# Retention and gated-MLP block: constants made on GpSimd, and the modulation weights issued without a hold

## The chip, the cores and the metric

The kernel runs on the 8 cores of one Trainium2 chip. Each core takes one batch element and there is no exchange between cores. The metric is the device time in microseconds of the slowest core. An execution is a few parts in a thousand steady.

## What is computed

Per batch element there are 2048 tokens and 256 context tokens of width 1024. Cut to what matters here:

```python
sh, sc, gt = split(silu(c) @ w_mod + b_mod, 3)          # modulation, from a 1024x3072 matrix
hx = rms_norm(x, norm_g) * (1 + sc) + sh                # the same for the context rows
lg = log_sigmoid(ret_decay)                             # one log decay per head, two directions
dmat = where(diff >= 0, exp(lg * diff), 0)              # 128x128, diff = row - column index
k_decay = exp(lg * (C - 1 - idx)); q_decay = exp(lg * (idx + 1))
q, k, v, z_a, u, v_g, z_b, g_a, g_b = split(hx @ w_in)
y_a = group_norm(retention both ways(q, k, v)) * silu(z_a)
y_b = gelu(u) * (ws @ layer_norm(gelu(v_g)) + bs) * silu(z_b)
x = x + gt * ((sigmoid(g_a) * (y_a @ w_proj_a) + sigmoid(g_b) * (y_b @ w_proj_b)) @ w_out)
return rms_norm(x, final_norm_g)
```

All matrix products run in bf16; the inputs are float32 in memory.

## The kernel before

The program is written by hand, engine by engine, with semaphores (`ev`), so the order of the calls is the order of the queues. It has a start (the rows of x are normed, transposed and modulated into `hxT`, and head 0's q and k are made), then four heads of retention, then the MLP branch, the merge and the output product.

The start is what the change touches:

- **Loads.** SP (`sp_start`) issues `cT`, `colv`, `ropec`, eight tiles of x (`sp_x`, 128 rows of 1024 float32, 0.52 MB each, into `xs`), then `cmat` and `rowA`. The next eight tiles of x wait for the sixth modulation product (`mod_mm[5]`). GpSimd (`pool_start`) issues the loads that convert float32 to bf16: `ident`, two pieces of head 0's weights (`wh`), and the twelve pieces of the modulation matrix (`wm`, of which 0 to 7 are needed in the start). Each such piece is 1.05 MB read and 0.52 MB written. Between `wm` 0 and `wm` 1 GpSimd waits until x tile 5 has landed. The two engines issue to two queues: the page calls SP's q1 hardware_dynamic and GpSimd's q0 software_dynamic. Both are served by the same 16 DMA engines.
- **Statistics.** For tile t ScalarE squares and sums the row (L822), takes Ln and Exp (L825, L828), and VectorE scales it into `xb` (L1139).
- **Modulation step kt, eight times.** TensorE multiplies `wm[kt]` with silu(c) (`pe_mod`, L354 with 2 columns); VectorE makes `acol`, `bcol` (`dve_ab`); TensorE transposes the kt-th 128 columns of all eight `xb` tiles into one PSUM bank (`pe_xtk`, L385); VectorE (even kt, L1161) or ScalarE (odd kt, L833) writes `hxT[kt]`; TensorE adds the kt-th term of three q and k products (`pe_first`, L445, six matmuls). The bank is single, so the transposes of kt+1 wait for `hxT[kt]`. The transposes of kt = 0 need all eight tiles of x.
- **Decays.** Between its parts of those steps ScalarE makes the decay tables of the four heads from `cmat` (the index differences and two masks) and `rowA` (`act_decays`, L862 to L873).
- Tiles 8 to 17 follow with `act_stat`, `dve_xb` and the transposes of L415 (`pe_xtr`).

Of the kernel before, what the change touches and what calls it, by code (L numbers as in the profile page):

```python
# [19 lines left out]
LN16 = float(np.log(1.0 / 16.0))  # L20
# [33 lines left out]
def build():  # L54
    nc = bass.Bass("TRN2", target_bir_lowering=False)

    def dram_in(name, shape):
        return nc.dram_tensor(name, list(shape), F32, kind="ExternalInput").ap()
# [2 lines left out]
    ctx_d = dram_in("ctx", [NCTX, D])  # L61
    cT_d = dram_in("cT", [128, 8, 2])
    wm_d = dram_in("wm", [12, 128, 2, 8, 128])
    colv_d = dram_in("colv", [128, 64])
    rowA_d = dram_in("rowA", [1, 264])
    fg_d = dram_in("fg", [1, D])
    lnb_d = dram_in("lnb", [1, D])
    bs_d = dram_in("bs", [1, 8 * 128])
    cmat_d = dram_in("cmat", [128, 4, 128])
    ropec_d = dram_in("ropec", [128, 2, 64])  # L70
    ident_d = dram_in("ident", [128, 128])
    wsT_d = dram_in("wsT", [128, 8, 128])
# [26 lines left out]
    ident = m.take("ident", [128, 128], BF16)  # L99
# [4 lines left out]
    qdec = m.take("qdec", [128, H, 2, 128], F32)  # L104
# [41 lines left out]
    tmp8 = m.take("tmp8", [128, 2, 8], F32)  # L146
    ss = m.take("ss", [128, 20], F32)
    lss = m.take("lss", [128, 20], F32)
    rstd = m.take("rstd", [128, 20], F32)
    rowA = m.take("rowA", [128, 264], F32)  # L150
    m = Cursor(nc, ring_at + 2 * 8192)
    cmat = m.take("cmat", [128, 4, 128], F32)
    tmpE = m.take("tmpE", [128, H, 2, 128], F32)
    m = Cursor(nc, misc_at)
# [78 lines left out]
    def ev(name, keys, step=1):  # L233
        return Ev(nc, name, list(keys), step)
# [4 lines left out]

    d_cT = ev("d_cT", [0], 16)  # L240
    d_colv = ev("d_colv", [0], 16)
    d_dec = ev("d_dec", range(2), 16)
    d_ident = ev("d_ident", [0], 16)
    d_xs = [ev(f"d_xs{i}", [t for t in tiles if t % 8 == i], 16) for i in range(8)]
    d_wm = [ev(f"d_wm{j}", [j], 16) for j in range(12)]
    d_wh = [ev(f"d_wh{s}", heads, 16) for s in range(4)]
# [131 lines left out]
    def pe_xtk(pe, kt):  # L378

        if kt == 0:  # L380
            pe.wait_ge(d_ident.sem, d_ident[0])
        for t in range(8):
            if kt == 0:
                pe.wait_ge(xb_done.sem, xb_done[t])
            last = pe.transpose(psb(6)[:, t * 128:(t + 1) * 128], xb[t][:, kt * 128:(kt + 1) * 128], ident[:])  # L385
        last.then_inc(xtk_done.sem, 1)
# [463 lines left out]

    def act_lg(act):
        act.wait_ge(d_colv.sem, d_colv[0])
        act.wait_ge(d_dec.sem, d_dec[1])
        act.activation(out=tmp8[:, 0, :], in_=rowA[:, 0:8], func=AF.Exp, scale=-1.0).then_inc(t8_done.sem, 1)
        act.wait_ge(t8_done.sem, t8_done[0])
        act.activation(out=tmp8[:, 1, :], in_=tmp8[:, 0, :], func=AF.Ln, bias=1.0).then_inc(t8_done.sem, 1)

    def act_decays(act, h):

        if h == 0:  # L860
            act.wait_ge(lg_done.sem, lg_done[0])
            act.activation(out=gC[:], in_=lg[:], func=AF.Exp, scale=float(C))  # L862
        lf = lg[:, h:h + 1]
        lb = lg[:, 4 + h:5 + h]
        act.activation(out=tmpE[:, h, 0, :], in_=cmat[:, 0, :], func=AF.Exp, scale=lf)
        act.activation(out=tmpE[:, h, 1, :], in_=cmat[:, 1, :], func=AF.Exp, scale=lb)
        act.activation(out=qdec[:, h, 0, :], in_=rowA[:, 8:136], func=AF.Exp, scale=lf, bias=LN16)
        act.activation(out=qdec[:, h, 1, :], in_=rowA[:, 136:264], func=AF.Exp, scale=lb, bias=LN16)
        act.activation(out=kdec[:, h:h + 1], in_=colv[:, 48:49], func=AF.Exp, scale=lf)
        act.activation(out=kdec[:, 4 + h:5 + h], in_=colv[:, 49:50], func=AF.Exp, scale=lb)  # L870
        for j in range(2):
            act.activation(out=cdec[:, j, h:h + 1], in_=colv[:, 50 + j:51 + j], func=AF.Exp, scale=lf)
            last = act.activation(out=cdec[:, j, 4 + h:5 + h], in_=colv[:, 52 + j:53 + j], func=AF.Exp, scale=lb)  # L873
        last.then_inc(dec_done.sem, 1)
# [632 lines left out]
    def pool_norm(pool, c):  # L1507
# [4 lines left out]
        if c >= 4:  # L1512
# [7 lines left out]
        pool.tensor_scalar(out=gnm[:, o4:o4 + 1], in0=gmv[:, o4, 0:1], scalar1=grs[:, o4:o4 + 1], scalar2=-1.0,  # L1520
                           op0=ALU.mult, op1=ALU.mult).then_inc(gnm_done.sem, 1)

    def pool_start(pool):
        pool.dma_start(out=ident[:], in_=ident_d).then_inc(d_ident.sem, 16)
        pool_wh(pool, 0, 1)
        pool_wh(pool, 0, 0)
        pool_wm(pool, 0)
        pool.memset(ss[:], 0.0).then_inc(ss_set.sem, 1)
        pool.memset(mhalf[:], -0.5).then_inc(mhalf_set.sem, 1)
        pool.wait_ge(d_xs[5].sem, d_xs[5][5])  # L1530
        for j in range(1, 8):
# [12 lines left out]
        pool_wm(pool, 10)
        pool_wm(pool, 11)
# [109 lines left out]
    def sp_start(sp):  # L1655
        sp.dma_start(out=cT[:], in_=cT_d).then_inc(d_cT.sem, 16)
        sp.dma_start(out=colv[:], in_=colv_d).then_inc(d_colv.sem, 16)
        sp.dma_start(out=ropec[:], in_=ropec_d).then_inc(d_rope.sem, 16)
        for t in range(8):
            sp_x(sp, t)  # L1660
        sp.dma_start(out=cmat[:], in_=cmat_d).then_inc(d_dec.sem, 16)
        sp.dma_start(out=rowA[:], in_=rowA_d.partition_broadcast(128)).then_inc(d_dec.sem, 16)
        sp.wait_ge(mod_mm.sem, mod_mm[5])
        for t in range(8, 18):
            sp_x(sp, t)
        for b in blocks:
            sp_ktr(sp, 0, b)
# [88 lines left out]
def _host_consts():  # L1756
    f32 = np.float32
    n = np.arange(N)
    r = (n // 64).astype(f32)
    col = (n % 64).astype(f32)  # L1760
    quarter = 64
    inv = np.power(f32(10000.0), -np.arange(quarter, dtype=f32) / f32(quarter)).astype(f32)
    ang = np.concatenate([r[None, :] * inv[:, None], col[None, :] * inv[:, None]], axis=0).astype(f32)
    rope = np.stack([np.cos(ang), np.sin(ang)], axis=1).astype(f32)
    ropec = np.zeros((128, 2, 64), f32)
    ropec[0:64, :, 0:32] = rope[0:64, :, ::64]
    ropec[64:128] = rope[64:128, :, 0:64]
    j = np.arange(128, dtype=f32)[:, None]
    i = np.arange(128, dtype=f32)[None, :]
    diffF = np.maximum(i - j, 0)  # L1770
    diffB = np.maximum(j - i, 0)
    maskF = (i >= j).astype(f32) / 16.0
    maskB = (j > i).astype(f32) / 16.0
    cmat = np.stack([diffF, diffB, maskF, maskB], axis=1).astype(f32)
    return ropec, cmat


def _prepare(inputs):
    f32 = np.float32
    g = {k: np.asarray(v, dtype=f32) for k, v in inputs.items()}  # L1780
    w_in = g["w_in"][0]
    ropec, cmat = _host_consts()
    shared = {}
    wmod = _kt_layout(g["w_mod"][0]).reshape(128, 8, 24, 128)
    pairs = [(8 + j, j) for j in range(8)] + [(16 + 2 * j, 17 + 2 * j) for j in range(4)]
    shared["wm"] = np.ascontiguousarray(np.stack([np.stack([wmod[:, :, a], wmod[:, :, b]], axis=1) for a, b in pairs]))
    colv = np.zeros((128, 64), f32)
# [12 lines left out]
    rowA = np.zeros((1, 264), f32)  # L1800
    rowA[0, 0:4] = g["ret_decay_fwd"][0]
    rowA[0, 4:8] = g["ret_decay_bwd"][0]
    rowA[0, 8:136] = np.arange(128, dtype=f32) + 1.0
    rowA[0, 136:264] = 128.0 - np.arange(128, dtype=f32)
    shared["rowA"] = rowA
# [39 lines left out]
```

## Time and profile before

| | |
|---|---|
| time, median of 3 runs | 832.39 us (832.27 to 833.63) |
| the profiled execution | 833.32 us, its span on the slowest core (core 4) 832.3 us |
| spans of the cores | 827.4 to 832.3 us |
| busy share of the span | PE 94%, DVE 53%, ACT 50%, POOL 39% |
| granted TensorE clock | 0.997 to 0.999 of full |
| DMA | 72.08 MB written by the engines' queues, 87 GB/s mean |

PE is the matmul part of TensorE, DVE VectorE, ACT ScalarE, POOL GpSimd. In rows of waits and of the timeline, "[x <-Y]" says that the engine stood idle x us before and that Y ended it.

### The profile page before, as it was taken

The numbers are of one execution on the slowest core, as the hardware profiler recorded it, in microseconds if no ns is written. First come the engines' busy times: TensorE is split into PE (matmuls) and PEld (weight loads), VectorE is DVE, ScalarE is ACT, GpSimd is POOL, SyncE is SP. The second block draws the span as 40 slices with busy tenths as digits, with TensorE's granted clock in tenths as the row PEclk, the third lists the DMA queues.
The fourth block names the chain that finished last, engine by engine and source line by source line (L and its number), as shares of the span: only waits on it lengthen the run. The fifth ranks groups of instructions, "written<-read, shape, count | busy, mean of one in ns | idle before, by whom it ended". The sixth has DMA issues, their size and how long they took to land.

```text
span 832.3 us, 14840 instructions; the slowest of 8 cores (827.4 to 832.3 us)
## 1 busy us (share of the span) xinstructions
PE 778.5 (94%) x4586; PEld 428.1 (51%) x4672; DVE 441.9 (53%) x749; ACT 412.5 (50%) x886; POOL 325.8 (39%) x409
## 2 busy tenths in 40 slices
PE   0388999999999999999999999999999999999997
PEld 0246656765766667655544544444444444444443
DVE  0337857787887879754525458871111111111576
ACT  6577577668667776876546552231111111111444
POOL 1215525842863567166523246654333322211000
PEclk9999999999999999999999999999999999999999
DMA  8999472215214312651072131000433222210585
GB/s 163 222 216 209 83 122 52 40 33 109 40 27 88 66 27 52 115 102 27 14 154 53 52 66 37 1 26 26 102 77 78 77 48 51 50 51 1 190 296 222
DMA packets 50220, 72.08 MB, mean 87 GB/s; under 512 B 36448, under 2 KB 36832, under 8 KB 48736
## 3 DMA queue, kind: packets, MB, share of 16 engines
q0 software_dynamic: 5904, 29.66, 20.8%
q1 hardware_dynamic: 44096, 41.21, 17.3%
q8 instruction: 40, 0.66, 0.3%
q14 instruction: 36, 0.29, 0.1%
q10 hardware_dynamic: 144, 0.26, 0.1%
HBM read 84.00 MB, written 8.39 MB: 111 GB/s over the span
## 4 chain that ended last, share of the span: by engine, by line
PE 80%; DMA 6%; DVE 4%; ACT 4%; issue 3%; POOL 2%; SPq 1%; ACTq 0%; DVEq 0%; POOLq 0%
PE ps L354 54%; PE ps L524 10%; PE ps L665 7%; PE ps L567 5%; DMA sb_xs<-x 4%; DMA sb_wm<-wm 2%; POOL sb_szb L1609 2%; PE ps L631 2%; DVE sb_ybA L1430 2%; PE ps L584 1%; PE ps L466 1%; ACT sb_szb L1090 1%; ACT sb_junk L822 1%; DVE sb_ybB L1430 1%; SPq L1635 0%
## 5 line engine op out<-in xcount | busy, mean ns | idle before, releaser
L354 PE MATMUL ps<-sb_hxT,sb_w4s 128*128 128x512 bf16 x502 | 114.9, 379 | 0.6
L1437 DVE TENSOR_TENSOR sb_sga<-ps,sb_sga 128x512 f32<-128x512 f32 x32 | 22.1, 692 | 174.5 <-ACT sb_sgb L1100 174.5
L1099 ACT ACTIVATE sb_sga<-ps 128x512 f32<-128x512 f32 x32 | 19.1, 597 | 178.2 <-PE ps L354 178.2
L1619 POOL TENSOR_TENSOR sb_mT<-sb_sga,sb_sgb 128x512 bf16<-128x512 f32 x32 | 40.4, 1261 | 154.7 <-DVE sb_sgb L1438 154.7
L524 PE MATMUL ps<-sb_hxT,sb_wh 128*128 128x512 bf16 x361 | 86.6, 379 | 0.8
L354 PEld LDWEIGHTS ps<-sb_hxT,sb_w4s 128*128 128x128 bf16 x512 | 50.0, 98 | 60.4 <-issue 0.2
L1501 POOL TENSOR_TENSOR sb_qfb<-sb_q,sb_qdec 128x256 bf16<-128x256 bf16 x64 | 43.0, 671 | 80.1 <-DVE sb_kS L1230 58.8
L1487 POOL TENSOR_TENSOR sb_k<-sb_rtmp 128x512 bf16<-128x512 f32 x32 | 41.3, 1311 | 72.1 <-DVE sb_rtmp L1192 72.1
L354 PE MATMUL ps<-sb_wh,sb_hxT 128*128 128x256 bf16 x512 | 62.5, 277 | 0.4
L567 PE MATMUL ps<-sb_hxT,sb_wh 128*128 128x512 bf16 x246 | 62.2, 379 | 0.5
L354 PE MATMUL ps<-sb_hxT,sb_wZ 128*128 128x512 bf16 x248 | 59.7, 379 | 1.7 <-ACT sb_szb L1090 0.4
L354 PE MATMUL ps<-sb_yaT,sb_w4s 128*128 128x512 bf16 x251 | 60.0, 379 | 0.3
L1254 DVE SCALAR_TENSOR_TENSOR sb_S<-sb_S,sb_gC,ps 128x512 f32<-128x512 f32 x60 | 44.6, 744 | 25.0 <-PE ps L631 24.4
L665 PE MATMUL ps<-sb_hxT,sb_wU 128*128 128x512 bf16 x248 | 57.4, 379 | 0.4
L524 PEld LDWEIGHTS ps<-sb_hxT,sb_wh 128*128 128x128 bf16 x384 | 37.6, 98 | 36.3
L1241 DVE SCALAR_TENSOR_TENSOR sb_S<-sb_S,sb_gC,ps 128x512 f32<-128x512 f32 x60 | 44.8, 747 | 21.5 <-PE ps L584 11.2
L354 PEld LDWEIGHTS ps<-sb_wh,sb_hxT 128*128 128x128 bf16 x512 | 50.8, 99 | 9.7
L354 PE MATMUL ps<-sb_wV,sb_hxT 128*128 128x512 bf16 x251 | 55.2, 379 | 0.3
L354 PE MATMUL ps<-sb_woutb,sb_mT 128*128 128x512 bf16 x250 | 55.1, 379 | 0.3
L904 ACT ACTIVATE sb_Tb<-sb_S 128x512 bf16<-128x512 f32 x64 | 39.6, 628 | 13.2 <-DVE sb_S L1241 8.9
L1191 DVE TENSOR_TENSOR sb_rtmp<-ps,sb_rope 128x512 f32<-128x512 f32 x64 | 43.8, 684 | 4.4 <-PE ps L445 2.2
L927 ACT ACTIVATE sb_Sf<-sb_S 128x512 bf16<-128x512 f32 x64 | 39.9, 624 | 11.6 <-DVE sb_S L1254 11.5
(162 smaller groups left out, 1433.5 us busy)
## 6 DMA issues: line engine op xcount, KB each, us to landing
sb_xs<-x SPq DMA_DIRECT2D x32, 512.0 KB, 8.9
sb_wh<-wh POOLq DMA_DIRECT2D x16, 512.0 KB, 9.4
sb_w4s<-w POOLq DMA_DIRECT2D x8, 1024.0 KB, 8.7
y<-sb_xs SPq DMA_DIRECT2D x15, 512.0 KB, 3.3
sb_wm<-wm POOLq DMA_DIRECT2D x12, 512.0 KB, 12.0
sb_wst<-wout SPq DMA_DIRECT2D x8, 512.0 KB, 4.0
sb_wU<-wB POOLq DMA_DIRECT2D x1, 2048.0 KB, 15.7
sb_wV<-wB POOLq DMA_DIRECT2D x1, 2048.0 KB, 15.0
```

Source lines behind the costliest of these rows:

```text
L354: last = pe.matmul(out, l, r, start=(i == 0), stop=(i == len(pairs) - 1))
L524: last = pe.matmul(ps[bank][:], wh[:, w, kt, half * 128:(half + 1) * 128], hxT[:, kt, b * 512:(b + 1) * 512], start=(kt == 0), stop=(kt == 7))
L567: last = pe.matmul(ps[zn % 4][:], wh[:, 3, kt, dt * 128:(dt + 1) * 128], hxT[:, kt, tb * 512:(tb + 1) * 512], start=(kt == 0), stop=(kt == 7))
L665: last = pe.matmul(ps[n % 4][:], wU[:, kt, g * 128:(g + 1) * 128], hxT[:, kt, tb * 512:(tb + 1) * 512], start=(kt == 0), stop=(kt == 7))
L904: act.activation(out=Tb[:, c, :, :], in_=S32[:, 1, cur, :, :], func=AF.Copy).then_inc(tb_done.sem, 1)
L927: act.activation(out=Sf[c % 2][:], in_=S32[:, 0, c % 2, :, :], func=AF.Copy).then_inc(sf_done.sem, 1)
L1191: dve.tensor_tensor(out=rt[:, 0, :], in0=ps[bank][:], in1=(cs, sn)[f], op=ALU.mult)
L1241: dve.scalar_tensor_tensor(out=S32[:, 1, 1 - cur, :, :], in0=S32[:, 1, cur, :, :], scalar=gC[:, 4 + h:5 + h], in1=ps[6 + (c + 1) % 2][:].r ...
L1254: dve.scalar_tensor_tensor(out=S32[:, 0, 1 - cur, :, :], in0=S32[:, 0, cur, :, :], scalar=gC[:, h:h + 1], in1=ps[6][:].rearrange("p (a b) ...
L1487: pool.tensor_tensor(out=dst[:, f, :], in0=rt[:, 0, :], in1=rt[:, 1, :], op=(ALU.subtract, ALU.add)[f]).then_inc(rope_add.sem, 1)
L1501: pool.tensor_tensor(out=qfb[c % 3][:, 0, :, :], in0=q, in1=qdec[:, h, 0, :].unsqueeze(1).broadcast_to([128, 2, 128]), op=ALU.mult)
L1619: pool.tensor_tensor(out=mT[:, dtile, tb * 512:(tb + 1) * 512], in0=sga[n % 2][:], in1=sgb[n % 2][:], op=ALU.add).then_inc(m_done.sem, 1)
```

## The change

`ident`, `cmat` and the position rows of `rowA` are no longer loaded. GpSimd makes them with three index patterns (`iota`) and five comparisons or maxima, in the place where it waited for x tile 5; the wait is gone. The eight decay logits move into eight new columns of `colv`. ScalarE and TensorE wait for GpSimd's semaphores (`cst_set`, `ident_set`) in place of the loads' semaphores.

```diff
-    d_dec = ev("d_dec", range(2), 16)
-    d_ident = ev("d_ident", [0], 16)
+    dif_set = ev("dif_set", [0])
+    ident_set = ev("ident_set", [0])
+    cst_set = ev("cst_set", [0])
...
     def pe_xtk(pe, kt):
 
         if kt == 0:
-            pe.wait_ge(d_ident.sem, d_ident[0])
+            pe.wait_ge(ident_set.sem, ident_set[0])
...
     def act_lg(act):
         act.wait_ge(d_colv.sem, d_colv[0])
-        act.wait_ge(d_dec.sem, d_dec[1])
-        act.activation(out=tmp8[:, 0, :], in_=rowA[:, 0:8], func=AF.Exp, scale=-1.0).then_inc(t8_done.sem, 1)
+        act.activation(out=tmp8[:, 0, :], in_=colv[:, 64:72], func=AF.Exp, scale=-1.0).then_inc(t8_done.sem, 1)
...
         if h == 0:
+            act.wait_ge(cst_set.sem, cst_set[0])
             act.wait_ge(lg_done.sem, lg_done[0])
...
+    def pool_consts(pool):
+
+        dif = tmpE[:, 0, 0, :]
+        pool.iota(dif, pattern=[[1, 128]], base=0, channel_multiplier=-1,
+                  allow_small_or_imprecise_dtypes=True).then_inc(dif_set.sem, 1)
+        pool.iota(steps[:, 0, :], pattern=[[1, 128]], base=1, channel_multiplier=0,
+                  allow_small_or_imprecise_dtypes=True)
+        pool.iota(steps[:, 1, :], pattern=[[-1, 128]], base=128, channel_multiplier=0,
+                  allow_small_or_imprecise_dtypes=True)
+        pool.wait_ge(dif_set.sem, dif_set[0])
+        pool.tensor_scalar(out=ident[:], in0=dif, scalar1=0.0, scalar2=None,
+                           op0=ALU.is_equal).then_inc(ident_set.sem, 1)
+        pool.tensor_scalar(out=cmat[:, 0, :], in0=dif, scalar1=0.0, scalar2=None, op0=ALU.max)
+        pool.tensor_scalar(out=cmat[:, 1, :], in0=dif, scalar1=-1.0, scalar2=0.0, op0=ALU.mult, op1=ALU.max)
+        pool.tensor_scalar(out=cmat[:, 2, :], in0=dif, scalar1=0.0, scalar2=1.0 / 16.0, op0=ALU.is_ge, op1=ALU.mult)
+        pool.tensor_scalar(out=cmat[:, 3, :], in0=dif, scalar1=0.0, scalar2=1.0 / 16.0, op0=ALU.is_lt,
+                           op1=ALU.mult).then_inc(cst_set.sem, 1)
+
     def pool_start(pool):
-        pool.dma_start(out=ident[:], in_=ident_d).then_inc(d_ident.sem, 16)
         pool_wh(pool, 0, 1)
         pool_wh(pool, 0, 0)
         pool_wm(pool, 0)
         pool.memset(ss[:], 0.0).then_inc(ss_set.sem, 1)
         pool.memset(mhalf[:], -0.5).then_inc(mhalf_set.sem, 1)
-        pool.wait_ge(d_xs[5].sem, d_xs[5][5])
+        pool_consts(pool)
         for j in range(1, 8):
             pool_wm(pool, j)
...
         for t in range(8):
             sp_x(sp, t)
-        sp.dma_start(out=cmat[:], in_=cmat_d).then_inc(d_dec.sem, 16)
-        sp.dma_start(out=rowA[:], in_=rowA_d.partition_broadcast(128)).then_inc(d_dec.sem, 16)
         sp.wait_ge(mod_mm.sem, mod_mm[5])
```

GpSimd's queue from its second part of the start on, before (`d_xs5` is the semaphore of x tile 5, `sb_wm` the modulation pieces, `sb_wh` the weights of head 0):

```order
L1524 DMA sb_ident<-ident 128x128 [waits barrier_Pool_Activation_PE_DVE_SP_gather]
L1470 DMA sb_wh<-wh 128x2048 x2
L1477 DMA sb_wm<-wm 128x2048
L1528 MEMSET sb_ss 128x20
L1529 MEMSET sb_mhalf 128x1
L1477 DMA sb_wm<-wm 128x2048 [waits d_xs5]
L1477 DMA sb_wm<-wm 128x2048 x6
L1470 DMA sb_wh<-wh 128x2048
```

The same place of GpSimd's queue with the change:

```order
L1469 DMA sb_wh<-wh 128x2048 [waits barrier_Pool_Activation_PE_DVE_SP_gather]
L1469 DMA sb_wh<-wh 128x2048
L1476 DMA sb_wm<-wm 128x2048
L1544 MEMSET sb_ss 128x20
L1545 MEMSET sb_mhalf 128x1
L1525 IOTA sb_tmpE 128x128
L1527 IOTA sb_steps 128x128
L1529 IOTA sb_steps 128x128
L1532 TENSOR_SCALAR sb_ident<-sb_tmpE 128x128 [waits dif_set]
L1534 TENSOR_SCALAR sb_cmat<-sb_tmpE 128x128
L1537 TENSOR_SCALAR sb_cmat<-sb_tmpE 128x128
L1476 DMA sb_wm<-wm 128x2048 x7
```

The load of `ident` is gone from the head, eight computing instructions stand where the wait was (two more like L1534 stand between the last two), and the seven modulation pieces follow with no wait for x.

SP's queue at the same time, before:

```order
L1635 DMA sb_xs<-x 128x1024 x8
L1661 DMA sb_cmat<-cmat 128x512
L1662 DMA sb_rowA<-rowA 128x264
L1635 DMA sb_xs<-x 128x1024 [waits mod_mm,xb_done]
L1635 DMA sb_xs<-x 128x1024 [waits xb_done] x7
```

And with the change:

```order
L1651 DMA sb_xs<-x 128x1024 x8
L1651 DMA sb_xs<-x 128x1024 [waits mod_mm,xb_done]
L1651 DMA sb_xs<-x 128x1024 [waits xb_done] x7
L1651 DMA sb_xs<-ctx 128x1024 [waits xb_done] x2
```

Only the two loads behind the eight tiles of x are gone; the wait for `mod_mm` stands where it stood. The orders of TensorE, VectorE and ScalarE are unchanged.

## Rows read from the trace of the kernel before

**Rows 1.** The page: PE's busy time, and the chain that ended last, by engine.

```profile
PE 778.5 (94%) x4586; PEld 428.1 (51%) x4672; DVE 441.9 (53%) x749; ACT 412.5 (50%) x886; POOL 325.8 (39%) x409
...
PE 80%; DMA 6%; DVE 4%; ACT 4%; issue 3%; POOL 2%; SPq 1%; ACTq 0%; DVEq 0%; POOLq 0%
```

**Rows 2.** Busy time by stretch: length, PE, PEld, DVE, ACT, POOL, clock, DMA.

```profile
106.00:832.00 726.00, 714.02 (x4028) 386.23 (x4104) 392.60 (x655) 344.32 (x728) 293.62 (x369) 1.00 0.32 73
```

**Rows 3.** The chain in order of time, 0 to 80 us: start, duration, what.

```profile
5.89 21.18 DMA sb_xs<-x
...
30.25 19.50 DMA sb_wm<-wm
...
51.11 10.97 DMA sb_xs<-x
```

**Rows 4.** DMA issues at 2.45, 3.4, 7.4, 27.6 us: KB, us to landing.

```profile
sb_xs<-x SPq DMA_DIRECT2D x1, 512.0 KB, 9.9
...
sb_wm<-wm POOLq DMA_DIRECT2D x1, 512.0 KB, 18.6
sb_xs<-x SPq DMA_DIRECT2D x1, 512.0 KB, 18.6
...
sb_xs<-x SPq DMA_DIRECT2D x1, 512.0 KB, 22.6
...
sb_wm<-wm POOLq DMA_DIRECT2D x1, 512.0 KB, 8.7
```

**Rows 5.** Queues in 8:14, then 22:27, then 40:44: packets, MB written, share.

```profile
q0 software_dynamic: 164, 0.61, 71.6%
q1 hardware_dynamic: 160, 0.59, 29.8%
...
q1 hardware_dynamic: 443, 1.60, 103.4%
...
q0 software_dynamic: 188, 0.67, 101.0%
```

**Rows 6.** Timeline, 20 to 37 us: start, duration, engine, line, what.

```profile
22.41 0.37 PE L385 MATMUL ps<-sb_ident,sb_xb 128*128 128x128 bf16 x2
...
27.61 4.36 POOL L1477 DMA_DIRECT2D sb_wm<-wm  x7 [23.60 <-DMA sb_xs<-x]
...
30.88 1.06 ACT L822 ACTIVATE sb_junk<-sb_xs 128x1024 bf16<-128x1024 f32 x1
...
33.62 0.26 PE L385 MATMUL ps<-sb_ident,sb_xb 128*128 128x128 bf16 x1 [1.36 <-DVE sb_xb L1139]
...
34.06 0.81 DVE L1161 TENSOR_SCALAR sb_hxT<-ps,sb_acol,sb_bcol 128x1024 bf16<-128x1024 bf16 x1 [0.33 <-PE ps L385]
...
36.54 0.57 PE L354 MATMUL ps<-sb_sc,sb_wm 128*128 128x2 bf16 x16 [2.66 <-DMA sb_wm<-wm]
```

**Rows 7.** Timeline, 43 to 58 us: the modulation steps.

```profile
43.10 0.38 ACT L865 ACTIVATE sb_tmpE<-sb_cmat,sb_lg 128x128 f32<-128x128 f32 x1
...
45.38 1.19 ACT L833 ACTIVATE sb_hxT<-ps,sb_bcol,sb_acol 128x1024 bf16<-128x1024 bf16 x1
...
49.99 0.54 PE L354 MATMUL ps<-sb_sc,sb_wm 128*128 128x2 bf16 x16 [1.31 <-DMA sb_wm<-wm]
...
51.16 1.21 ACT L833 ACTIVATE sb_hxT<-ps,sb_bcol,sb_acol 128x1024 bf16<-128x1024 bf16 x1
...
56.69 1.21 ACT L833 ACTIVATE sb_hxT<-ps,sb_bcol,sb_acol 128x1024 bf16<-128x1024 bf16 x1 [2.05 <-PE ps L385]
```

**Rows 8.** Timeline, 59 to 69 us: ScalarE and TensorE at tiles 8 to 11.

```profile
59.72 1.06 ACT L822 ACTIVATE sb_junk<-sb_xs 128x1024 bf16<-128x1024 f32 x1 [1.82 <-DMA sb_xs<-x]
...
68.49 1.05 PE L415 MATMUL ps<-sb_ident,sb_xb 128*128 128x128 bf16 x16 [2.04 <-DVE sb_xb L1139]
```

**Rows 9.** GpSimd's groups by shape: busy us and mean ns of one.

```profile
L1501 POOL TENSOR_TENSOR sb_qfb<-sb_q,sb_qdec 128x256 bf16<-128x256 bf16 x64 | 43.0, 671 | 80.1 <-DVE sb_kS L1230 58.8 <-PE ps L354 21.1
...
L1595 POOL TENSOR_SCALAR sb_ll<-sb_lmv 128x1 f32<-128x1 f32 x16 | 3.5, 218 | 40.5 <-DVE sb_lmv L1397 38.9 <-ACT sb_vln L1084 1.6
```

More of the change, by code:

```diff
@@ L63, in build @@
     wm_d = dram_in("wm", [12, 128, 2, 8, 128])
-    colv_d = dram_in("colv", [128, 64])
-    rowA_d = dram_in("rowA", [1, 264])
+    colv_d = dram_in("colv", [128, 72])
     fg_d = dram_in("fg", [1, D])
@@ L68, in build @@
     bs_d = dram_in("bs", [1, 8 * 128])
-    cmat_d = dram_in("cmat", [128, 4, 128])
     ropec_d = dram_in("ropec", [128, 2, 64])
@@ L88, in build @@
     yaT = m.take("yaT", [128, 8, N], BF16)
-    colv = m.take("colv", [128, 64], F32)
+    colv = m.take("colv", [128, 72], F32)
     acol = m.take("acol", [128, 2, 8], F32)
@@ L149, in build @@
     rstd = m.take("rstd", [128, 20], F32)
-    rowA = m.take("rowA", [128, 264], F32)
+    steps = m.take("steps", [128, 2, 128], F32)
     m = Cursor(nc, ring_at + 2 * 8192)
@@ L866, in act_decays @@
         act.activation(out=tmpE[:, h, 1, :], in_=cmat[:, 1, :], func=AF.Exp, scale=lb)
-        act.activation(out=qdec[:, h, 0, :], in_=rowA[:, 8:136], func=AF.Exp, scale=lf, bias=LN16)
-        act.activation(out=qdec[:, h, 1, :], in_=rowA[:, 136:264], func=AF.Exp, scale=lb, bias=LN16)
+        act.activation(out=qdec[:, h, 0, :], in_=steps[:, 0, :], func=AF.Exp, scale=lf, bias=LN16)
+        act.activation(out=qdec[:, h, 1, :], in_=steps[:, 1, :], func=AF.Exp, scale=lb, bias=LN16)
         act.activation(out=kdec[:, h:h + 1], in_=colv[:, 48:49], func=AF.Exp, scale=lf)
@@ L1204, in dve_masks2 @@
         dve.wait_ge(dec_done.sem, dec_done[H - 1])
-        dve.wait_ge(d_dec.sem, d_dec[1])
+        dve.wait_ge(cst_set.sem, cst_set[0])
         for h in heads:
@@ L1767, in _host_consts @@
     ropec[64:128] = rope[64:128, :, 0:64]
[L1768 to L1775, printed above, removed]
+    return ropec
 def _prepare(inputs):
@@ L1781, in _prepare @@
     w_in = g["w_in"][0]
-    ropec, cmat = _host_consts()
+    ropec = _host_consts()
     shared = {}
@@ L1786, in _prepare @@
     shared["wm"] = np.ascontiguousarray(np.stack([np.stack([wmod[:, :, a], wmod[:, :, b]], axis=1) for a, b in pairs]))
-    colv = np.zeros((128, 64), f32)
+    colv = np.zeros((128, 72), f32)
     colv[:, 0:24] = _col_layout(g["b_mod"][0])
@@ L1798, in _prepare @@
     colv[:, 53] = 128.0 + p
+    colv[:, 64:68] = g["ret_decay_fwd"][0][None, :]
+    colv[:, 68:72] = g["ret_decay_bwd"][0][None, :]
     shared["colv"] = colv
[L1800 to L1805, printed above, removed]
     shared["fg"] = np.ascontiguousarray(g["final_norm_g"][None, :])
@@ L1808, in _prepare @@
     shared["bs"] = np.ascontiguousarray(g["mlp_bs"][0].reshape(1, 8 * 128))
-    shared["cmat"] = cmat
     shared["ropec"] = ropec
```

## The prediction

> **What bounds the kernel now.** I read the page first: PE is busy for 94% of the span and the chain that ended last is PE for four fifths [rows 1]. Then the busy time by stretch: from 106 us to the end PE works 714 of 726 us [rows 2]. So nothing that happens in the start is made up for later; a microsecond lost or won before about 100 us comes out at the end. Then the chain in order of time over the start, which is made of transfers: 21.2 us of x, 19.5 us of modulation pieces, 11.0 us of x again [rows 3]. Then what each transfer took to land [rows 4], and how the two queues shared the DMA engines [rows 5]. Last, the timeline, for what PE, ACT and DVE did between the landings [rows 6 to 8].
>
> **Where the end of the start comes from.** The eight modulation steps can begin only when all eight tiles of x are in, because each step transposes a slice of all eight. After that the steps follow one another through one PSUM bank. So two things set the end: when x tile 7 lands, and whether piece j of `wm` is there at step j. The order in which bytes arrive counts, not their sum.
>
> **How the queues share.** Between 8 and 14 us both queues have work: q0 moved 164 packets, q1 160, one for one, and 0.61 against 0.59 MB written [rows 5]. A q0 packet reads twice its bytes, so q0 held 72% of the engines' time and q1 30%. The landings say the same: `wm` 0, issued at 3.3, and x tile 2, issued at 3.4, both took 18.6 us, landing at 21.9 and 22.0; x tile 0 landed at 2.45 + 9.9 = 12.35 [rows 4]. That is (22.0 - 12.35)/2 = 4.83 us for a tile of x while q0 has work. From 22 on, q0 is empty and q1 moves 1.60 MB in 5 us [rows 5], 1.64 us for a tile of 0.524 MB. Tile 7 lands at 7.4 + 22.6, about 30 us [rows 4]. q0 alone moves 0.67 MB in 4 us [rows 5], 3.1 us for a piece.
>
> **The change, part by part.**
>
> *The hold removed.* Now GpSimd issues seven pieces at 27.6 us, after 23.6 us of waiting [rows 6]. Without the wait they stand in q0 from about 8 us. q0 then holds eleven loads instead of three and is never empty while x is coming. So tiles 3 to 7 come at 4.83 us each in place of 1.64: tile 7 lands at 22.0 + 5 x 4.83 = 46.2 us. Bounds: by the bytes of the 8 to 14 us stretch a tile takes 0.524/(0.59/6) = 5.3 us, tile 7 at 48.5; by the two queues alone, 3.1 + 1.64 = 4.74 us, tile 7 at 45.7. I take 4.83, since it comes from landings.
>
> Before, tile 7's square starts at 30.88 and the transposes of step 0 end at 33.88 [rows 6]: 3.0 us, which do not change. There ACT had run 0.9 us behind the landing; at one tile in 4.8 us it does not queue. So the transposes of step 0 end at 49.2 instead of 33.88: **+15.3 us**.
>
> *What the early pieces give back.* With x tile 7, `wm` 5 has landed too, since the queues go in step; `wm` 6 and 7 follow at 49.3 and 52.4, far ahead of their steps. Three waits vanish. (a) The one before step 1: PE waits 2.66 us for `wm` 1 and starts at 36.54; its product and the next transposes could have run as soon as DVE had emptied the bank, at 34.87 [rows 6]. The transposes would have begun near 35.1 instead of 36.94: **-1.85 us**. (b) The later waits, 1.31 us at 49.99 the longest [rows 7]. Here ACT is what is late next: it writes `hxT` at 45.38 and 51.16 only behind its decay tables [rows 7], so step 4 gains 0.15 and step 5 0.17. From step 6 on ACT has no tables in front and the step is PE's product, transposes and six matmuls: I count step 6's transposes 1.0 us earlier and step 7's 1.2, so ACT's last write at 56.69 [rows 7] comes 1.25 us earlier: **-1.25 us**. If ACT is slower than that, it is 0; if PE alone set the pace, 3.0.
>
> *The next tiles of x.* They are issued after the product of step 5, as before. Before, they shared with `wm` 6, 7 and the v weights: ACT waited 1.82 us for tile 8 [rows 8]. With the change q0 is empty by 56 us (52.4 + 3.1), before they are issued near 63, and they come at 1.64 us each, faster than ACT's 1.68. ACT starts right behind its last write. What is late next is DVE: it has four rope halves first and then three of these tiles. The last of tiles 8 to 11 is ready 0.65 us earlier of the 2.04 us that PE waits [rows 8]: **-0.65 us**, at most -2.0.
>
> *The constants on GpSimd.* Eight instructions of 128x128. No row has an iota or that width. From below, a 128x1 tensor_scalar takes 0.22 us, from above a 128x256 product 0.67 [rows 9]: 1.8 to 5.4 us for eight; I take half of the wider one, 0.34 each, 2.7 us. They lie between 3.2 and at most 9 us. The identity is first read at 22.41 [rows 6] and `cmat` at 43.10 [rows 7]; both are later with the change. Behind them stand the pieces of q0, which has work from before until 21.9. So they cost **0**, and would until they took over 15 us.
>
> *The loads removed.* `ident` leaves GpSimd's queue, so q0 starts 0.7 us earlier: a little for `wh`, a little against x, 0. `cmat` and `rowA` stood behind tile 7 in q1, 0.4 MB or 1.2 us; what they delayed was `wm` 1, whose wait is already gone in (a): 0. ScalarE's and PE's new waits fall on semaphores set by 9 us: 0.
>
> **Sum.** 15.3 - 1.85 - 1.25 - 0.65 = +11.55 us. Against the profiled execution's 833.3 us that is 844.9; its median is 832.4, 0.9 lower, so I say **844.0 us**, slower by 1.4%. By its bounds: tile 7 between 45.7 and 48.5, returns between 2.5 and 6.9, so 840.3 to 847.5.
>
> The Trainium skill, "DMA: Bandwidth & Descriptors", section Specifications, gives an HBM limit of about 358 GB/s for a core. An estimate by it: a tile of x and a piece of `wm` read 1.57 MB together, 4.4 us, tile 7 at 44.0 and the sum +9.4. The landings here are slower, and they decide.
>
> **Rivals.**
>
> *Only the bytes count (faster).* Adding up what must be read before step 7, the change reads 0.4 MB less, and the dip of the DMA engines behind the hold goes. If x kept its pace, the gains of (a), (b) and the next tiles would stand alone: 832.4 - 3.75 = 828.6. It speaks for it that PE waits for `wm` now. Against it: one packet for one packet [rows 5], and tile 2 landing with `wm` 0 [rows 4]. It decides if a tile beside a full q0 takes under 1.64 + 3.75/5 = 2.4 us. Chance 0.06.
>
> *The pieces reach the queue late (no change, or slower by less).* If the constants or a full ring kept GpSimd from issuing beyond 22 us, x would run alone for a while; each microsecond of that lets 0.6 of a tile through instead of 0.2, and gives 2 us back; held to 27.6 us, it is the kernel before, 832. The seven issues at 27.6 took 4.36 us without a stall with eight loads open [rows 6]; eleven were never open. A ring that frees an entry when a load lands would still keep q0 busy, at no gain to x. Chance 0.08, of which 0.03 within 0.2%.
>
> *More than the sum.* x gets less than half the packets, or a slower core's tile 7 lands past 49 us: over 847.5. Chance 0.06.
>
> **How the numbers follow.** The forecast has 0.80, with 841 to 847.5 as its own. With 0.2% as what a measurement can tell from no change: slower 0.91 (the forecast, the last rival, and 0.05 of the second), same 0.03, faster 0.06. The range for 8 in 10 is 839.5 to 847.5: it drops the faster rival, most of the second and the last.
>
> **What would show it.** Right: x tile 7 lands near 46 us with tiles 4.8 apart; q0 and q1 go packet for packet until then; step 0's last transpose at 49; no wait for `wm` after it; ACT goes from `hxT` to tile 8 without a wait; the constants done by 9 us; from the first head on all is as before, 11 to 12 us later. Wrong: tiles of x 2 us apart beside a full q0; GpSimd's issues of `wm` spread beyond 22 us; or PE idle time of the later start shrinking by more than 4 us.

## The result and the profile after

The changed kernel takes 845.58 us (845.51 to 845.84), the kernel before 832.33 in the same runs: a ratio of 1.0158, 95% interval 1.0143 to 1.0173, slower by 13.3 us. The forecast was 844.0, its range 839.5 to 847.5. The profiled execution has a span of 844.4 us on its slowest core, against 832.3. Some executions, of either kernel, are longer with a lower granted clock on one die; they are left out of every time and ratio below.

The page of the changed kernel, the two rows that answer to [rows 1]:

```profile
PE 776.6 (92%) x4586; PEld 427.9 (51%) x4672; DVE 442.1 (52%) x749; ACT 413.1 (49%) x886; POOL 328.7 (39%) x416
...
PE 80%; DMA 5%; ACT 4%; DVE 4%; issue 3%; POOL 3%; SPq 1%; ACTq 0%; DVEq 0%; POOLq 0%
```

PE does the same work in a longer span. The chain over the start, which had 21.2 us of x, 19.5 of `wm` and 11.0 of x [rows 3], now has one long transfer and no `wm` at all:

```profile
8.27 39.89 DMA sb_xs<-x
48.29 1.16 ACT sb_junk L821 x2
50.14 0.77 DVE sb_xb L1138
51.48 0.82 DVE sb_hxT L1160
52.44 1.01 PE ps L384 x8
```

x tile 7 was issued at 8.27 us and lands at 48.2; before it was issued at 7.0 and landed at 29.6 [rows 4]. The queues in the stretch 27 to 40 us (packets, MB, share of the engines):

```profile
q0 software_dynamic: 412, 1.50, 65.2%
q1 hardware_dynamic: 408, 1.47, 37.3%
```

That is packet for packet, as in the first stretch of [rows 5], but now until x is through: a tile of x takes 0.524/(1.47/13) = 4.6 us where it took 1.64 alone. The Trainium skill, "DMA: Bandwidth & Descriptors", section Queues, rings and completion order, says that a DMA engine takes turns among the queues that have work, a packet each; by that rule the counts are equal, and the trace agrees.

The issues of x tile 0 (at 2.45 us) and of `ropec` (at 1.99), and their us to landing:

```profile
sb_xs<-x SPq DMA_DIRECT2D x1, 512.0 KB, 12.6
sb_ropec<-ropec SPq DMA_DIRECT2D x1, 64.0 KB, 8.4
```

x tile 0 took 9.9 us before [rows 4]. The small `ropec` landed at 5.4 before and lands at 10.3 now.

GpSimd's timeline, 3 to 12 us, for the constants:

```profile
3.42 0.28 POOL L1525 IOTA sb_tmpE<- 128x128 f32 x1
...
4.02 0.59 POOL L1532 TENSOR_SCALAR sb_ident<-sb_tmpE 128x128 bf16<-128x128 f32 x1
...
6.52 0.66 POOL L1537 TENSOR_SCALAR sb_cmat<-sb_tmpE 128x128 f32<-128x128 f32 x1
7.24 3.78 POOL L1476 DMA_DIRECT2D sb_wm<-wm  x7
```

They end at 7.2 us, 3.8 us after they began and almost 16 us before the identity is read (at 23.0), and the seven pieces follow at once; all seven are issued by 11.0. The modulation steps and the next tiles, to be set beside [rows 6 to 8]:

```profile
48.29 1.06 ACT L821 ACTIVATE sb_junk<-sb_xs 128x1024 bf16<-128x1024 f32 x1 [3.43 <-DMA sb_xs<-x]
...
51.04 0.27 PE L384 MATMUL ps<-sb_ident,sb_xb 128*128 128x128 bf16 x1 [4.90 <-DVE sb_xb L1138]
51.29 0.57 PE L353 MATMUL ps<-sb_sc,sb_wm 128*128 128x2 bf16 x16
...
52.44 1.01 PE L384 MATMUL ps<-sb_ident,sb_xb 128*128 128x128 bf16 x8 [0.58 <-DVE sb_hxT L1160]
...
70.76 1.21 ACT L832 ACTIVATE sb_hxT<-ps,sb_bcol,sb_acol 128x1024 bf16<-128x1024 bf16 x1 [0.76 <-PE ps L384]
71.86 1.05 ACT L821 ACTIVATE sb_junk<-sb_xs 128x1024 bf16<-128x1024 f32 x1
...
81.80 1.05 PE L414 MATMUL ps<-sb_ident,sb_xb 128*128 128x128 bf16 x16 [1.29 <-DVE sb_xb L1138]
```

The product with `wm` 1 follows the transposes of step 0 with no wait for a piece; ACT goes from its last `hxT` straight to tile 8. The delay against before is 13.3 us at the transposes of tiles 8 to 11, 12.0 us when the context products begin (101.08 before, 113.06 now), and 12.1 at the end.

### The profile page after: what moved, and what is told of

Its sections match the earlier page's. It is cut to its first block, busy times and chain, and to the rows that moved or that the text cites. A ratio compares the mean times of both kernels' runs of the same rounds, so it can differ in the third digit from the quotient of the medians.

```text
span 844.4 us, 14931 instructions; the slowest of 8 cores (842.4 to 844.4 us)
## 1 busy us (share of the span) xinstructions
PE 781.9 (93%) x4672; PEld 428.1 (51%) x4672; DVE 442.1 (52%) x749; ACT 413.7 (49%) x886; POOL 328.1 (39%) x416
## 4 chain that ended last, share of the span: by engine, by line
PE 85%; DMA 5%; ACT 4%; DVE 2%; issue 2%; SPq 1%; POOL 1%; DVEq 0%; ACTq 0%; POOLq 0%
PE ps L353 58%; PE ps L523 10%; PE ps L664 7%; DMA sb_xs<-x 5%; PE ps L566 4%; PE ps L630 2%; PE ps L583 1%; PE ps L465 1%; PE ps L771 1%; POOL sb_k L1486 1%; DVE sb_xb L1138 1%; SPq L1651 1%; PE ps L444 1%; ACT sb_junk L821 0%; ACT sb_hxT L832 0%
## 5 line engine op out<-in xcount | busy, mean ns | idle before, releaser
L523 PE MATMUL ps<-sb_hxT,sb_wh 128*128 128x512 bf16 x384 | 89.7, 379 | 0.0
L566 PE MATMUL ps<-sb_hxT,sb_wh 128*128 128x512 bf16 x256 | 64.4, 379 | 0.0
L353 PE MATMUL ps<-sb_wh,sb_hxT 128*128 128x256 bf16 x512 | 60.8, 273 | 0.0
L353 PE MATMUL ps<-sb_wV,sb_hxT 128*128 128x512 bf16 x256 | 55.6, 379 | 0.0
L353 PE MATMUL ps<-sb_woutb,sb_mT 128*128 128x512 bf16 x256 | 55.4, 379 | 0.0
L903 ACT ACTIVATE sb_Tb<-sb_S 128x512 bf16<-128x512 f32 x64 | 39.7, 630 | 13.3 <-DVE sb_S L1240 8.9
L926 ACT ACTIVATE sb_Sf<-sb_S 128x512 bf16<-128x512 f32 x64 | 40.0, 625 | 11.6 <-DVE sb_S L1253 11.5
```

What stands on the lines that cost most here:

```text
L353: last = pe.matmul(out, l, r, start=(i == 0), stop=(i == len(pairs) - 1))
L523: last = pe.matmul(ps[bank][:], wh[:, w, kt, half * 128:(half + 1) * 128], hxT[:, kt, b * 512:(b + 1) * 512], start=(kt == 0), stop=(kt == 7))
L566: last = pe.matmul(ps[zn % 4][:], wh[:, 3, kt, dt * 128:(dt + 1) * 128], hxT[:, kt, tb * 512:(tb + 1) * 512], start=(kt == 0), stop=(kt == 7))
L903: act.activation(out=Tb[:, c, :, :], in_=S32[:, 1, cur, :, :], func=AF.Copy).then_inc(tb_done.sem, 1)
L926: act.activation(out=Sf[c % 2][:], in_=S32[:, 0, c % 2, :, :], func=AF.Copy).then_inc(sf_done.sem, 1)
```

## The experiments

Each is given as a ratio to the kernel before on the same chip, with the 95% interval. There were four chips. The kernel before took 835.1 us on the one that ran the hold put back, the hold taken out, the hold until tile 4 and the constants first; 835.1 on that of the two queues and of x ahead; 834.8 on that of the changed kernel again, the holds until tiles 3 and 2 and both together; 832.9 on that of the two fillers. Landings are read from the slowest core of each profile, which is not always the same core.

**The hold put back.** The changed kernel, with this line more:

```diff
         pool_consts(pool)
+        pool.wait_ge(d_xs[5].sem, d_xs[5][5])
         for j in range(1, 8):
```

> The changed kernel with GpSimd's wait for x tile 5 put back between the constants and modulation piece 1; all else as changed. Theory (the early pieces slow x): x tile 7 lands near 30 us, the time is that of the kernel before, 832, or up to 1.2 us less since cmat and rowA no longer stand ahead of piece 1 in the DMA engines. Rival (making the constants on GpSimd, or the new semaphores, costs): it stays near 845.

Ratio 0.9983 (0.9972 to 0.9994), 1.4 us faster than before; tile 7 landed at 29.9. Making the constants in place of loading them costs nothing, and even gives a little. All of the slowdown comes with the missing hold.

**Only the hold taken out.** The kernel before, all its loads kept:

```diff
-        pool.wait_ge(d_xs[5].sem, d_xs[5][5])
```

> The kernel before with only GpSimd's wait for x tile 5 taken out; ident, cmat and rowA are loaded as before. Theory: the whole slowdown comes with it; by the trace of the changed kernel the part that the removed ident load may have added at the head (x tile 0 landing 2.7 us late) should be missing, so 843 to 844, x tile 7 landing near 46. Rival (constants cost): 832 to 834.

Ratio 1.0119 (1.0100 to 1.0139), 9.9 us slower. So the slowdown needs no constants. `ropec` landed at 5.1 us, tile 0 at 13.0 and tile 7 at 46.8: with `ident` still at the head of q0, x is 1.4 us earlier than in the changed kernel. Over all eight cores tile 7 landed at 46.1 to 47.2 here and at 46.7 to 48.2 there, `ropec` at 5.1 to 5.9 and at 9.0 to 10.3. What I had not expected is what came next. ACT's timeline there:

```profile
56.60 0.21 ACT L854 ACTIVATE sb_tmp<-sb_rowA 128x8 f32<-128x8 f32 x1 [3.12 <-DMA sb_rowA<-rowA]
57.48 0.21 ACT L862 ACTIVATE sb_gC<-sb_lg 128x8 f32<-128x8 f32 x1 [0.37 <-DVE sb_lg L1200]
```

`rowA` stands behind x in q1 and lands at 56.5; ACT waits for it with the decay tables, and the chain of that run goes through it:

```profile
8.53 47.98 DMA sb_rowA<-rowA
```

So without a hold the constants on GpSimd take away this wait of 3.1 us; with the hold `rowA` was there at 30.8, long before its use. That it made the changed kernel faster than this one is not shown: 1.0119 here, 1.0158 and 1.0135 (below) for the changed kernel.

**The changed kernel again**, on the chip of the holds until tile 3 and tile 2.

> The changed kernel itself once more, for a comparison on the same chip as the holds below: near 1.015 of the kernel before, x tile 7 near 48 us.

Ratio 1.0135 (1.0121 to 1.0149), 11.3 us; tile 7 at 49.2.

**How long to hold.** Three runs with the line of the first experiment for tile 4, 3 or 2 in place of 5:

```diff
+        pool.wait_ge(d_xs[4].sem, d_xs[4][4])      # or d_xs[3], d_xs[2]
```

> The changed kernel with a wait for x tile 4 in place of none, one tile earlier than before. Theory by tile rates of 1.64 alone and 4.8 us beside GpSimd's queue: piece 1 is issued near 25.5 us, tiles 5 to 7 share, tile 7 lands near 35 to 39, returns as in the changed kernel: 834 to 837, between the two kernels. Rival (the sum of bytes decides, the order not): 832 or less.

> The changed kernel with a wait for x tile 3. In the run with a wait for tile 4, piece 1 was issued at 24.8 us but its queue moved little before x was done at 28.5: some 3 us pass between the release of GpSimd and the first bytes of the piece. Theory: that lag is what makes a hold cost a gap when it ends late, and a hold that ends one tile earlier still lets x through: tile 7 near 29 to 31, 3 to 5 us faster than before, as the wait for tile 4 or a little better. Rival (tiles 4 to 7 share at 4.8 us from the release on): tile 7 near 38 and 836 or more against 832 to 835 of before.

> The changed kernel with a wait for x tile 2, which lands only when GpSimd's first three loads are through. Piece 1 is issued near 21.5, its bytes start near 24.5, so two or three tiles of x share at 4.8 us: tile 7 near 33 to 36, and the time between the wait for tile 4 (0.996 of before) and before itself. Rival (no hold is needed beyond the first three pieces, order does not count): 0.996 or less.

| hold until | `wm` 1 issued | x tile 7 lands | `wm` 7 lands | ratio |
|---|---|---|---|---|
| none | 7.2 | 49.2 | 51.9 | 1.0135 |
| tile 2 | 22.0 | 36.8 | 51.9 | 0.9966 (0.9952 to 0.9980) |
| tile 3 | 24.0 | 31.4 | 52.4 | 0.9944 (0.9930 to 0.9958) |
| tile 4 | 24.8 | 28.5 | 53.1 | 0.9958 (0.9943 to 0.9972) |
| tile 5 | 27.8 | 29.9 | 55.4 | 0.9983 (0.9972 to 0.9994) |

My expectation for tile 4 failed: it said 834 to 837 and tiles 5 to 7 at the shared rate; it measured 832.0, and they came at full rate. The queues of the run that holds until tile 3, whose piece 1 was issued at 24.0 us; first the stretch 24 to 27, where q1 alone is listed, then 28 to 31:

```profile
q1 hardware_dynamic: 260, 0.93, 97.4%
```

```profile
q0 software_dynamic: 117, 0.47, 94.0%
q1 hardware_dynamic: 35, 0.10, 9.4%
```

GpSimd's queue moves nothing in the first 3 us after the issue; its first packet comes at 27.55, a lag of 3.5 us. So a hold can end a little before x is through, and saves the gap behind it. With tile 4 piece 1 was issued 3.7 us before tile 7 landed and its bytes began at 26.8; tiles 5 to 7 came 1.3 to 1.5 us apart. With tile 3 the last tile was slowed, 3.1 us for it alone, and that was free as well, since ScalarE's row statistics ran without a wait for x and came to tile 7 only at 32.40:

```profile
30.72 1.06 ACT L821 ACTIVATE sb_junk<-sb_xs 128x1024 bf16<-128x1024 f32 x1
...
32.40 1.06 ACT L821 ACTIVATE sb_junk<-sb_xs 128x1024 bf16<-128x1024 f32 x1
```

Too early, x is late (tile 2); too late, the pieces are (tile 5, the hold of before). Both ends are in the table: from tile 5 down to 3 `wm` 7 comes 3 us earlier, and from tile 4 down to 2 x tile 7 comes 8 us later. The hold until tile 3 is some 4 us faster than the kernel before (830.9 us against 834.8). Its interval lies clear of that for tile 5, but it overlaps those for tiles 4 and 2, so that tile 3 is the best of them is not shown.

The lag of 3 us on which I built the expectation for tile 3 is not a constant. From the issue to the first packet of q0 it was 1.6 us at the head of the changed kernel (1.56 to 3.12), 1.8 before (27.61 to 29.38), 2.0 with the hold until tile 4 (24.80 to 26.78), 3.5 with tile 3 and 4.2 with tile 2 (21.97 to 26.12), each on its slowest core. No run separates what sets it.

**q0 starting later, no hold.** The changed kernel with the constants ahead of GpSimd's loads:

```diff
-        pool_wh(pool, 0, 1)
-        pool_wh(pool, 0, 0)
-        pool_wm(pool, 0)
         pool.memset(ss[:], 0.0).then_inc(ss_set.sem, 1)
         pool.memset(mhalf[:], -0.5).then_inc(mhalf_set.sem, 1)
         pool_consts(pool)
+        pool_wh(pool, 0, 1)
+        pool_wh(pool, 0, 0)
+        pool_wm(pool, 0)
```

> The changed kernel with the constants and memsets ahead of GpSimd's first loads, so that its queue starts about 4 us later and no wait for x. Theory of the head (the small loads of SP and x tile 0 are held up because GpSimd's big loads come first now that the ident load is gone): ropec lands after about 3.5 us instead of 8.4, x tile 0 near 12.4 or sooner instead of 15.05, tile 7 near 46 and the time 842.5 to 844. Rival (the total of bytes read before tile 7 decides, so the start of the queue gives nothing back): 845 to 846.

Ratio 1.0004 (0.9995 to 1.0014): as fast as the kernel before, with no hold. I had expected 2 us back and some 11 came. The first load of `wh` is issued at 4.95 instead of 1.56. Tile 0 lands at 8.9, tile 1 at 10.6, tiles 2 to 7 then at 15.0, 20.0, 24.5, 28.7, 34.6 and 38.7, 4.7 apart. The first packet of q0 came only at 10.29, 5.3 us after its issue. Until then q1 was alone; its row from 5.5 to 10 us, where no other queue is listed:

```profile
q1 hardware_dynamic: 299, 1.10, 94.0%
```

Two tiles had got through before q0 had bytes, and each tile got through alone saves 4.7 us of sharing: 9.4 of the 9.5 us by which tile 7 is earlier than in the changed kernel's first profile. I had counted only the delay of tile 0, though the prediction's own second rival has the right price (2 us for each microsecond that x is alone): from `ropec`'s landing at 5.5 to 10.3 that is 9.6 us.

**x on two queues, no hold.** ScalarE issues the odd tiles of x at its start, SP the even ones:

```diff
     def act_start(act):
+        for t in range(1, 8, 2):
+            act.dma_start(out=xs[t][:], in_=x_d[t * 128:(t + 1) * 128, :]).then_inc(d_xs[t].sem, 16)
...
-        for t in range(8):
+        for t in range(0, 8, 2):
             sp_x(sp, t)
         sp.wait_ge(mod_mm.sem, mod_mm[5])
```

> The changed kernel with x tiles 1, 3, 5 and 7 issued by ScalarE to its own queue at its start, tiles 0, 2, 4 and 6 by SP as before, no hold. Theory (each queue with work gets the same number of packets): x now gets two packets for one of GpSimd's, so two tiles take 3.1 + 2 x 1.64 = 6.4 us, 3.2 a tile instead of 4.7; tile 7 lands near 36 to 38, and the time is 832 to 836. Rival (SP's and ScalarE's queues share one turn): tile 7 lands near 48 and the time stays near 845. ScalarE's four issues are about 0.5 us each and delay its first work by 2 us, which is hidden.

Ratio 1.0007 (0.9998 to 1.0016), 835.73 us; the last tile of x landed at 36.6. The three queues from 9 to 15 us (q10 is ScalarE's):

```profile
q0 software_dynamic: 147, 0.54, 61.3%
q10 hardware_dynamic: 143, 0.52, 28.0%
q1 hardware_dynamic: 151, 0.18, 10.3%
```

Three queues, three equal counts, whatever a packet holds. q1's are mostly `ropec`'s short ones here (104 of 151 hold 512 bytes), and they cost it as many turns: SP's tile 0 landed only at 22.4, with tiles of 4.7 us behind it. The share is by queue and by packet; this is the mechanism of the slowdown, moved by hand.

**x ahead of all.** GpSimd issues nothing until x tile 5 is in:

```diff
+        pool.memset(ss[:], 0.0).then_inc(ss_set.sem, 1)
+        pool.memset(mhalf[:], -0.5).then_inc(mhalf_set.sem, 1)
+        pool_consts(pool)
+        pool.wait_ge(d_xs[5].sem, d_xs[5][5])
+        pool_wm(pool, 0)
+        pool_wm(pool, 1)
         pool_wh(pool, 0, 1)
         pool_wh(pool, 0, 0)
-        pool_wm(pool, 0)
-        pool.memset(ss[:], 0.0).then_inc(ss_set.sem, 1)
-        pool.memset(mhalf[:], -0.5).then_inc(mhalf_set.sem, 1)
-        pool_consts(pool)
-        for j in range(1, 8):
+        for j in range(2, 8):
```

> The changed kernel with the order of GpSimd's loads turned round: constants, then a wait for x tile 5, then modulation pieces 0 and 1, the two weight pieces of head 0, pieces 2 to 7. x has the DMA engines alone. Theory (the order in which bytes arrive decides): x tile 7 lands near 17 to 20 us, ScalarE's row statistics, which start behind its rope tables at 14 and take 1.68 us a tile, end near 29, step 0's transposes near 30 instead of 33.9; the pieces then land 3.1 us apart, piece 7 near 48 instead of 55: 4 to 7 us faster than the kernel before, 825 to 828. Rival (DMA bytes bound the start whatever the order): 831 to 833.

Ratio 0.9982 (0.9972 to 0.9992): 1.5 us faster than before, where I had expected 4 to 7. Tile 7 landed at 20.6, as expected, but `wm` 7 at 55.6. The windows of that run (the last three columns are clock, DMA share, GB/s):

```profile
12.00:18.00 6.00, 0.00 (x0) 0.00 (x0) 0.75 (x1) 5.79 (x9) 0.00 (x0) 1.00 0.95 314
18.00:21.00 3.00, 0.00 (x0) 0.00 (x0) 1.20 (x2) 2.63 (x9) 2.94 (x5) 1.00 0.44 147
```

Between x and the pieces the DMA engines stand more than half idle for 3 us. And TensorE, ready early, waits for bytes at nearly each step:

```profile
33.30 1.01 PE L444 MATMUL ps<-sb_hxT,sb_wh 128*128 128x512 bf16 x2 [0.75 <-DMA sb_wh<-wh]
36.72 1.86 PE L444 MATMUL ps<-sb_hxT,sb_wh 128*128 128x512 bf16 x4 [2.41 <-DMA sb_wh<-wh]
...
55.98 0.54 PE L353 MATMUL ps<-sb_sc,sb_wm 128*128 128x2 bf16 x16 [1.27 <-DMA sb_wm<-wm]
```

So here the bytes set the pace: `wm` 7 is the last of them, and x early is worth nothing beyond it. The reasoning of the prediction's first rival, that the bytes count, holds where x is early enough, and the forecast's, that the order counts, where x is late. The rival's 828.6 us was not reached. x ahead with an earlier release, which would close the gap of 3 us, was not run.

**Both together**: constants ahead of the loads, and a hold until tile 4.

```diff
+        pool.memset(ss[:], 0.0).then_inc(ss_set.sem, 1)
+        pool.memset(mhalf[:], -0.5).then_inc(mhalf_set.sem, 1)
+        pool_consts(pool)
         pool_wh(pool, 0, 1)
         pool_wh(pool, 0, 0)
         pool_wm(pool, 0)
-        pool.memset(ss[:], 0.0).then_inc(ss_set.sem, 1)
-        pool.memset(mhalf[:], -0.5).then_inc(mhalf_set.sem, 1)
-        pool_consts(pool)
+        pool.wait_ge(d_xs[4].sem, d_xs[4][4])
```

> The constants ahead of GpSimd's first loads, and a wait for x tile 4 ahead of modulation piece 1: the two orders that gave time back, together. Theory: ropec lands near 5.5 instead of 9.8, ScalarE starts its row statistics at 14 instead of 18.5, tile 7 lands near 28, step 0 comes 2 to 3 us earlier than with the wait alone; but piece 7 lands near 53 as before, since the bytes are the same, so only up to 1 us more is won: 0.994 to 0.997 of before. Rival (ScalarE's late start sets the pace with the wait alone): 0.992 to 0.994.

Ratio 0.9946 (0.9932 to 0.9961): the same as the hold for tile 3 alone. Step 0 was earlier, but on the slowest core `wm` 7 landed at 54.6 and TensorE waited 1.81 and 2.33 us for pieces 6 and 7. Five of the other cores waited for no piece.

**The clock after idle time.** In the trace of before, the 32 matmuls behind the transposes of tiles 8 to 11 take 5.32 us; the changed kernel's take 3.66. The window of before in the middle of them (its last three columns are clock, DMA share, GB/s), then the row itself:

```profile
70.00:72.00 2.00, 2.00 (x11) 1.40 (x10) 2.00 (x5) 1.93 (x3) 2.00 (x2) 0.50 1.49 357
```

```profile
69.38 5.32 PE L354 MATMUL ps<-sb_wh,sb_hxT 128*128 128x256 bf16 x32
```

The granted clock is 0.50 there, the 1.2 GHz level, after TensorE had idled 2.04 us [rows 8]. Two runs put matmuls whose result nobody reads into that idle time (the first line stands ahead of a later product, where the same semaphore has long been reached):

```diff
         else:
             pe.wait_ge(pt_done.sem, pt_done[h, b - 1])
+        pe.wait_ge(rope_mul.sem, rope_mul[0, 1, "k", 1])
...
         pe_v0(pe, 0)
+        pe.wait_ge(rope_mul.sem, rope_mul[0, 1, "k", 1])
+        for i in range(4):          # 8 in the second
+            pe.matmul(ps[4][:], wh[:, 0, i % 8, 0:128], hxT[:, i % 8, 0:512], start=True, stop=True)
         pe_xtr(pe, 2, 0)
```

> The kernel before with four matmuls of no use (128x512, into the bank that the next transposes overwrite) in TensorE's idle time ahead of the transposes of tiles 8 to 11. In the trace of before TensorE idles 2.04 us there, the granted clock then shows 0.50 in the stretch 70 to 72 us, and 32 matmuls take 5.32 us where they take 3.66 in the changed kernel, which idles 1.29. Theory (that idle time costs the clock, and the changed kernel got the difference back): the idle time is cut to about 1.1 us, the 32 matmuls take 3.66, the time falls by 1.5 us, 0.998 of before. Rival (the clock falls there for another cause, or the span of the 32 is an artefact): 1.000, and the clock row the same. If the filler is on the path on some cores it costs up to 1 us.

> The kernel with the wait for x tile 3 (0.9944 of before) with eight such matmuls at the same place, where it idles 2.90 us and the clock then shows 0.50. Theory: idle cut to about 1 us, 16 transposes take 1.05 instead of 1.71 and the 32 matmuls 3.66 instead of 4.70: 1.5 to 1.9 us less than the wait alone, 0.992 to 0.993 of before. Rival: 0.994 to 0.995.

Before, filled: 0.9995 (0.9986 to 1.0003). The hold until tile 3, filled: 0.9958 (0.9945 to 0.9972), against 0.9944 unfilled on another chip. In both profiles the clock stays at 1.00 and the 32 matmuls take 3.66 us, as the theory has it; the time does not show a gain. A likely reason is in the other cores of the profile of before: only core 4 has the 5.32 us. Core 1 idled 2.27 us at the same place, core 2 2.00, and theirs took 3.66. It is core 4's 832.3 us that the page showed; the next core has 831.0. The fall is not confined to that execution: the slowest cores of the hold put back, of x ahead and of the holds until tiles 4 and 3 have it too (idle time 2.04, 2.28, 3.19 and 2.90 us), and no core of the changed kernel, where all eight idled 1.28 to 1.29 us. In each fall at this place TensorE had idled 2.0 us or more, but such idle time does not suffice (core 3 of x ahead idled 2.67 and kept its clock), and the filler's worth stays open.

## Why the prediction came out, step by step

- **The order of bytes decides, and x is the one that is late**: shown, by the hold put back (0.9983), by the hold alone taken out (1.0119), and by the chain. The seven issues took 3.78 us with no stall, so the second rival's late pieces did not occur; tile 7 landed by 48.2 on every core of this profile, short of the third rival's 49 (in the second profile of the changed kernel, at 49.2).
- **Packets one for one**: shown with two queues (412 to 408) and with three (147, 143, 151). Tiles came 4.73 us apart, (48.2 - 15.1)/7, for 4.83.
- **Tile 7 at 46.2**: it was 48.2, 2.0 us late. The step that failed is "`ident` leaves GpSimd's queue, so q0 starts 0.7 us earlier: a little for `wh`, a little against x, 0". Tile 0 landed 2.7 us later than before, and `ropec` 4.9: the big packets of `wh` now stand against SP's small loads from the first. One more sign: the prediction has `wm` 5 land with tile 7, and it was `wm` 6 (48.0), so GpSimd's queue was a piece ahead. With `ident` kept, `ropec` lands at 5.1, `wm` 5 with tile 7, and tile 7 at 46.8; that is 1.4 us by the slowest cores and 0.8 by the medians over the cores (46.8 against 47.6), so 0.6 to 1.2 of the 2.0 us have no cause shown here. The later start of q0 shows the same lever from the other side.
- **3.0 us from tile 7's square to step 0's transposes**: 48.29 to 51.31, 3.0. The prediction took tile 7's landing before as 30 and ACT as 0.9 us behind it; it was 29.6 and 1.3, and the sum does not hang on either.
- **Step 0 later by 15.3**: 17.4, the 2 us of tile 7.
- **(a) 1.85 back**: 36.94 before and 52.44 now are 15.5 apart, so 1.9 came back.
- **(b) 1.25 back, ACT's tables next in line**: ACT's last write went from 56.69 to 70.76, 14.1, so 1.4 came back; and TensorE's longer waits from step 4 on are for ACT (0.99 and 1.25 us).
- **Next tiles, 0.65 back, DVE next in line**: 13.3 at those transposes, so 0.76 came back; the 1.29 us that remain end with DVE's `xb`.
- **Constants at no cost**: shown; 3.8 us for eight instructions where 2.7 was taken and 1.8 to 5.4 bounded it.
- **What was in no step**: core 4's slow clock in the profile of before, 1.66 us, which the comparison of the two profiles counts in favour of the changed kernel, and 0.35 us lost at the transposes of the context rows. 17.4 - 1.9 - 1.4 - 0.8 - 1.7 + 0.4 = 12.0, the delay of the context products. The sum of 11.6 was near this by two misses of opposite sign: 2.1 us more for tile 7, and 1.7 more given back, most of it the clock. The timed runs differ by 13.3, 1.2 more than the profiles; the profiled execution of before was itself 1.0 us above its median.
- **The rival of the bytes** was given the right verdict for this change and too little weight elsewhere: in x ahead, and on the slowest cores of both together and of the hold until tile 4, TensorE waits for pieces. It is not the limit of every faster version. With the holds until tiles 3 and 2 TensorE waited for no piece on any core; with tile 3 the chain runs through ScalarE's statistics up to step 0, and later through an x tile of the next group, issued at 48.7, which took 11.9 us to land.

## What to carry to other kernels

A queue that is never empty takes its turn at every packet, so loads issued early for later are paid by the load that is needed first; ask which transfer opens the serial part, and give it the engines until just before it is through. A hold can be too long as well as too short: on one side the first transfer is late and on the other the last. Here a release 3.7 us before the end of x still cost x nothing; the lag behind a release was 1.6 to 5.3 us on the slowest cores of these runs, so it has to be read from the trace of the order that is tried. And price a load that looks too small to matter by what stands behind it: a 32 KB load at the head of a queue kept the other queue's small loads 5 us earlier.

## What the runs showed of the hardware

- From a GpSimd issue to the first packet of its queue: 1.6 us at the head of the changed kernel (1.56 to 3.12), 3.5 with the hold until tile 3 (24.04 to 27.55), 5.3 with the constants first (4.95 to 10.29).
- Turns are by packet even when packets are short: q1 moved 151 packets of 0.18 MB in the time in which the others moved 0.52 and 0.54 MB.
- On GpSimd a 128x128 float32 iota takes 0.27 to 0.28 us and a tensor_scalar of that shape 0.57 to 0.66 us, as much as the 128x256 bf16 product of [rows 9].
- The granted clock fell to 0.50 on one core of eight at a place where three had idled 2.0 to 2.3 us.
